# The order of a preparation that runs beside a recurrence: loads, centring and exponentials

## The edit

The shared function `preparation` is no longer used for the core's own tokens. A new function does the same operations for them, with another place for many of them. Before, piece i of 14 stood at place `PREPARE[i]`; now every operation names its place itself.

```diff
+def own_preparation(sem, const, scaled, at, uT, lora, gate, bonus_s, lent):
...
+    def load(sp, u):
+        for tile, block, loaded in ((k_s, B_RK[u], k_in), (v_s, B_RV[u], v_in), (r_s, B_R[u], r_in)):
+            sp.dma_start(tile, uT[block][:, PRE:N]).then_inc(loaded, 16)
+    def sync_start(sp):
+        load(sp, 0)
+        sp.dma_start(up_s, at["up_own"][0]).then_inc(up_in, 16)
+    def sync_place(sp, u, place):
+        if place == 9 and u + 1 < PAIRS:
+            sp.wait_ge(pe_prep.sem, pe_prep.value(u, "xg"))
+            sp.dma_start(up_s, at["up_own"][u + 1]).then_inc(up_in, 16)
+        if place == 15 and u + 1 < PAIRS:
+            for s in (dve_prep, pool_prep, pe_prep):
+                sp.wait_ge(s.sem, s.whole(u + 1))
+            load(sp, u + 1)
...
-    PREPARE = [0, 2, 3, 4, 5, 6, 7, 8, 9, 10, 11, 12, 13, 14]
-
     def walk(front, solve, turn, level, scan, prepare, prepared):
 
         def beside(m, place):
-            for piece, at_place in enumerate(PREPARE):
-                if m < PAIRS and at_place == place:
-                    prepare(m, piece)
+            if m < PAIRS:
+                prepare(m, place)
```

More of the change, by code:

```diff
@@ L521, in preparation, with pool_place, act_place, tanhs @@
     made.pool_waits = pool_waits
+    return made
+def own_preparation(sem, const, scaled, at, uT, lora, gate, bonus_s, lent):
+    C = DECAY_SCALE / 2
+    wd_s, ad_s, gd_s = lora
+    up_s, k_s, v_s, r_s, kk_s, t_s, sig_s, al_s, cum_s, kd_s, sq_s, er_s, midc_s, nrm_s, PR = (
+        lent[m] for m in ("up", "k", "v", "r", "kk", "t", "sig", "al", "cum", "kd", "sq", "er", "midc", "nrm", "PR"))
+    hs_s, id_s, ones_s = const.hs, const.id, const.ones
+    ea_s, eb_s = t_s, cum_s
+    up_in, k_in, v_in, r_in, exps_done, between_set = (
+        sem(m) for m in ("up_in", "k_in", "v_in", "r_in", "exps_done", "between_set"))
+    units = lambda names: [names] * PAIRS
+    dve_prep = Steps(sem("dve_prep"), units(
+        ["kkraw", "cum", "mid", "end", "centre", "before", "kfac", "clamp", "invert", "spread", "kk", "kb", "rb", "kka",
+         "xr", "xa", "bonus", "xb", "xk"]))
+    act_prep = Steps(sem("act_prep"), units(["sig", "square", "al", "norm", "g", "er", "vt", "ea", "eb"]))
+    pool_prep = Steps(sem("pool_prep"), units(["kdir"]))
+    pe_prep = Steps(sem("pe_prep"), units(["xw", "xa", "sumsq", "xg", "turnn", "turnv", "sumrb"]))
+    par_of, half_of = (lambda n, p: const.par[:, n, p:p + 1]), (lambda n, p: const.halves[:, n, p:p + 1])
+    side = lambda d: slice(d * TB, (d + 1) * TB)
+    chunks = lambda tile: tile[:, :].rearrange("p (c n) -> p c n", n=P)
+    each = lambda tile: tile[:, :].rearrange("p (d n) -> p d n", d=2)
+    twice = lambda tile: tile[:, 0:TB].unsqueeze(1).broadcast_to([P, 2, TB])
+    halves = [slice(c * P, (c + 1) * P) for c in range(CB)]
+    def load(sp, u):
[12 more added lines that the diff above has]
+            load(sp, u + 1)
+    def pool_place(pool, u, place):
+        if place == 5:
+            pool.wait_ge(dve_prep.sem, dve_prep.value(u, "kfac"))
+            pool_prep.done(pool.tensor_tensor(each(kd_s), each(kd_s), twice(k_s), ALU.mult), u, "kdir")
+    def act_place(act, u, place):
+        p = u
+        done = lambda ins, name: act_prep.done(ins, u, name)
+        pe_did = lambda name: act.wait_ge(pe_prep.sem, pe_prep.value(u, name))
+        dve_did = lambda name: act.wait_ge(dve_prep.sem, dve_prep.value(u, name))
+        def tanhs(tile, base):
+            for d in range(2):
+                ins = act.activation(tile[:, side(d)], PR[d], ACT.Tanh, scale=0.5, bias=half_of(base + d, p))
+            return ins
+        def exps(tile, srcs):
+            for d, (src, scale) in enumerate(srcs):
+                ins = act.activation(tile[:, side(d)], src[:, side(d)], ACT.Exp, scale=scale)
+            return ins
+        if place == 0:
+            if u:
+                act.wait_ge(dve_prep.sem, dve_prep.whole(u))
+                act.wait_ge(act_prep.sem, act_prep.whole(u))
+                act.wait_ge(pool_prep.sem, pool_prep.whole(u))
+            pe_did("xw")
+            done(tanhs(sig_s, W0), "sig")
+        if place == 1:
+            dve_did("kkraw")
+            done(act.activation(sq_s, kk_s[:, 0:TB], ACT.Square), "square")
+        if place == 2:
+            pe_did("xa")
+            done(tanhs(al_s, A0), "al")
+        if place == 4:
+            pe_did("xg")
+            done(act.activation(nrm_s[:, 0:TB // HD], PR[0][:, 0:TB // HD], ACT.Sqrt), "norm")
+            done(act.activation(gate[:, p, :], PR[1], ACT.Copy), "g")
+        if place == 6:
+            dve_did("before")
+            done(exps(er_s, ((cum_s, -C), (sig_s, C))), "er")
+        if place == 7:
+            pe_did("turnv")
+            done(act.activation(scaled.vt[:, p, SLOTS_PRE:NCH, :].rearrange("p a b -> p (a b)"), PR[0], ACT.Copy), "vt")
+        if place == 8:
+            done(exps(ea_s, ((sig_s, -C), (cum_s, C))), "ea")
+            act.wait_ge(act_prep.sem, act_prep.value(u, "ea"))
+            done(exps(eb_s, ((cum_s, C), (sig_s, -C))), "eb")
+            for tile in (scaled.mid, scaled.end):
+                act.activation(tile[:, p, :, :], tile[:, p, :, :], ACT.Exp, scale=-C).then_inc(exps_done, 1)
+    def dve_place(dve, u, place):
+        p = u
+        done = lambda ins, name: dve_prep.done(ins, u, name)
+        mine = lambda name: dve.wait_ge(dve_prep.sem, dve_prep.value(u, name))
+        act_did = lambda name: dve.wait_ge(act_prep.sem, act_prep.value(u, name))
+        pe_did = lambda name: dve.wait_ge(pe_prep.sem, pe_prep.value(u, name))
+        pool_did = lambda name: dve.wait_ge(pool_prep.sem, pool_prep.value(u, name))
+        loaded = 16 * (u + 1)
+        mid, end = (tile[:, p, :, :].rearrange("p d c -> p (d c)") for tile in (scaled.mid, scaled.end))
+        out = lambda name: scaled.own[:, p, "arbk".index(name), :, :]
+        if place == 0:
+            if u:
+                for s in (dve_prep, act_prep, pool_prep, pe_prep):
+                    dve.wait_ge(s.sem, s.whole(u))
+            dve.wait_ge(k_in, loaded)
+            done(dve.tensor_scalar(kk_s[:, 0:TB], k_s, par_of(K_K, p), None, ALU.mult), "kkraw")
+        if place == 1:
+            act_did("sig")
+            for c in range(2 * CB):
+                t = slice(c * P, (c + 1) * P)
+                ins = dve.tensor_tensor_scan(cum_s[:, t], ones_s[:, :], sig_s[:, t], 0.0, ALU.add, ALU.add)
+            done(ins, "cum")
+        if place == 2:
+            mine("cum")
+            done(dve.tensor_copy(midc_s[:, 0:2 * CB], chunks(cum_s)[:, :, P // 2 - 1]), "mid")
+            mine("mid")
+            done(dve.tensor_tensor(end, chunks(cum_s)[:, :, P - 1], midc_s[:, 0:2 * CB], ALU.subtract), "end")
+            dve.tensor_copy(mid, midc_s[:, 0:2 * CB])
+            mine("end")
+            done(dve.tensor_tensor(chunks(cum_s), chunks(cum_s), midc_s[:, 0:2 * CB].unsqueeze(2).broadcast_to([P, 2 * CB, P]),
+                                   ALU.subtract), "centre")
+        if place == 3:
+            act_did("al")
+            mine("centre")
+            done(dve.scalar_tensor_tensor(out=sig_s[:, :], in0=cum_s[:, :], scalar=-1.0, in1=sig_s[:, :],
+                                          op0=ALU.add, op1=ALU.subtract), "before")
+            done(dve.tensor_scalar(kd_s[:, :], al_s[:, :], half_of(K_A, p), const.ka1[:, p:p + 1], ALU.mult, ALU.add), "kfac")
+        if place == 5:
+            act_did("norm")
+            n = TB // HD
+            done(dve.tensor_scalar(nrm_s[:, 0:n], nrm_s[:, 0:n], 1e-12, None, ALU.max), "clamp")
+            mine("clamp")
+            done(dve.reciprocal(nrm_s[:, 0:n], nrm_s[:, 0:n]), "invert")
+            mine("invert")
+            done(dve.tensor_copy(t_s[:, 0:TB].rearrange("p (a c) -> p a c", c=HD),
+                                 nrm_s[:, 0:n].unsqueeze(2).broadcast_to([P, n, HD])), "spread")
+        if place == 6:
+            pe_did("turnn")
+            done(dve.tensor_tensor(kk_s[:, 0:TB], PR[0], kk_s[:, 0:TB], ALU.mult), "kk")
+        if place == 8:
+            pool_did("kdir")
+            pe_did("sumsq")
+            done(dve.tensor_tensor(sq_s, kd_s[:, side(0)], kd_s[:, side(1)], ALU.add), "kb")
+            mine("kb")
+            dve.wait_ge(r_in, loaded)
+            done(dve.scalar_tensor_tensor(out=sq_s, in0=r_s, scalar=const.rkh[:, p:p + 1], in1=sq_s, op0=ALU.mult, op1=ALU.mult),
+                 "rb")
+        if place == 9:
+            mine("kk")
+            done(dve.scalar_tensor_tensor(out=each(al_s), in0=each(al_s), scalar=1.0, in1=twice(kk_s), op0=ALU.add, op1=ALU.mult),
+                 "kka")
+            act_did("er")
+            done(dve.tensor_tensor(out("r"), r_s.unsqueeze(1).broadcast_to([P, 2, TB]), each(er_s), ALU.mult), "xr")
+        if place == 10:
+            act_did("ea")
+            done(dve.scalar_tensor_tensor(out=out("a"), in0=twice(kk_s), scalar=-1.0, in1=each(ea_s),
```

(69 more changed lines are left out.)

## What the kernel has to compute

```python
w_log = -softplus(-(w0 + tanh(wd) @ w_up)) - 0.5
decay = exp(-exp(w_log))
a = sigmoid(a0 + ad @ a_up)
g = sigmoid(gd) @ g_up
kk = k * k_k;  kk = kk / max(sqrt(sum(kk * kk)), 1e-12)
k_dir = k * (1 + (a - 1) * k_a)
for each direction:
    S = S * w_t + (S a_t) b_t^T + v_t k_t^T      # a_t = -kk, b_t = kk * a
    y_t = S r_t
bonus = sum(r * mean over directions(k_dir) * r_k) * v
```

## Where the time went without the edit

| | |
|---|---|
| time, median of 3 runs | 974.14 us (973.29 to 974.57) |
| the profiled execution's own time | 978.28 us |
| its span, slowest core (core 1) | 976.4 us |
| spans of all cores | 961.0 to 976.4 us |
| mean granted TensorE clock of core 1 | 0.937 |
| busy, TensorE matmuls | 870.5 us, 89% |
| busy, VectorE | 573.8 us, 59% |
| busy, ScalarE | 385.6 us, 39% |
| busy, GpSimd | 200.4 us, 21% |

### Profiler output for the unedited kernel

The page is one execution under the profiler, slowest core; times in us unless marked ns, Lnnn a source line. Parts: engine busy times, 40 slices in busy tenths (PEclk is TensorE's granted clock), DMA queues, the critical chain, the costliest instruction groups (busy, mean ns, idle before and its releaser), DMA issues. The chain is left out here.

```text
span 976.4 us, 16812 instructions; the slowest of 8 cores (961.0 to 976.4 us)
## 1 busy us (share of the span) xinstructions
PE 870.5 (89%) x6646; PEld 804.3 (82%) x6646; DVE 573.8 (59%) x1086; ACT 385.6 (39%) x708; POOL 200.4 (21%) x393
## 2 busy tenths in 40 slices
PE   5999989999388978799899999888999799999995
PEld 4899988989164557788888888888999699999995
DVE  5833584777563146666855654317677776666443
ACT  4512452534230434455333223216454554544431
POOL 4311130222500334243433543100000200000001
PEclk9999997999689988898999999967999799999998
DMA  6515241432400120221121110303656266666551
GB/s 164 150 43 150 102 127 62 139 115 74 124 1 24 30 73 24 55 49 31 30 53 30 30 21 16 138 1 109 197 171 193 88 188 178 184 184 183 180 178 44
DMA packets 58585, 95.99 MB, mean 98 GB/s; under 512 B 26854, under 2 KB 34630, under 8 KB 58380
## 3 DMA queue, kind: packets, MB, share of 16 engines
q1 hardware_dynamic: 58124, 93.86, 32.6%
q0 software_dynamic: 384, 1.07, 0.4%
HBM read 81.65 MB, written 12.47 MB: 96 GB/s over the span
## 5 line engine op out<-in xcount | busy, mean ns | idle before, releaser
L87 PE MATMUL fi_b<-fi_h_hi,fi_whi 128*128 128x256 f32 x480 | 140.1, 292 | 9.1 <-DVE fi_h_lo L2135 9.1
L87 PE MATMUL pr_u_ps<-pr_h_hi,pr_whi 128*128 128x258 f32 x456 | 135.0, 296 | 6.0 <-DVE pr_wlo L847 5.0
L87 PE MATMUL fi_b<-fi_h_hi,fi_wlo 128*128 128x256 f32 x480 | 138.4, 288 | 0.0
L87 PE MATMUL fi_b<-fi_h_lo,fi_whi 128*128 128x256 f32 x480 | 138.3, 288 | 0.0
L87 PE MATMUL pr_u_ps<-pr_h_lo,pr_whi 128*128 128x258 f32 x456 | 130.4, 286 | 0.0
L87 PE MATMUL pr_u_ps<-pr_h_hi,pr_wlo 128*128 128x258 f32 x456 | 130.3, 286 | 0.0
L2125 DVE TENSOR_TENSOR fi_wlo<-spare,fi_whi 128x1024 fp32r<-128x1024 f32 (+1 forms) x100 | 119.3, 1197 | 12.9 <-ACT fi_whi L2029 9.8
L2029 ACT ACTIVATE fi_whi<-spare 128x1024 fp32r<-128x1024 f32 (+1 forms) x100 | 103.2, 1034 | 27.7 <-PE fi_b L87 22.9
L87 PEld LDWEIGHTS fi_b<-fi_h_hi,fi_whi 128*128 128x128 f32 x480 | 94.7, 197 | 10.4 <-issue 5.8
L87 PEld LDWEIGHTS pr_u_ps<-pr_h_hi,pr_whi 128*128 128x128 f32 x456 | 88.0, 193 | 9.0 <-DVE pr_wlo L847 4.4
L87 PEld LDWEIGHTS fi_b<-fi_h_hi,fi_wlo 128*128 128x128 f32 x480 | 94.9, 198 | 0.0
(11 more groups left out here) (335 smaller groups left out, 1988.2 us busy)
## 6 DMA issues: line engine op xcount, KB each, us to landing
spare<-w_rest SPq DMA_DIRECT2D x92, 512.0 KB, 4.0
pr_w<-w_in SPq DMA_DIRECT2D x21, 512.0 KB, 5.0
uT<-branches SPq DMA_DIRECT2D x9, 512.0 KB, 3.0
pp_work<-xT SPq DMA_DIRECT2D x16, 258.0 KB, 4.0
blocks_a<-rf_abk SPq DMA_DIRECT2D x12, 256.0 KB, 2.4
spare<-w_rest SPq DMA_DIRECT2D x8, 384.0 KB, 3.9
blocks_a<-rw_abk SPq DMA_DIRECT2D x8, 256.0 KB, 2.4
rf_abk<-uT SPq DMA_DIRECT2D x13, 128.0 KB, 2.5
```

The lines of the kernel that those rows point to most:

```text
L87: mm = pe.matmul(out, w[a](k), x[b](k), start=start and k == 0 and part == 0, stop=stop and k == kt - 1 and part == 2)
```

## Timing with the edit

Run time went down by 0.72%.

| | before | after |
|---|---|---|
| median of 6 runs, beside each other | 975.4 us (973.29 to 978.92) | 969.26 us (966.67 to 1036.77) |
| ratio | | 0.9928, 95% interval 0.9903 to 0.9953 |
| span of the slowest core in the profiled execution | 976.4 us | 965.1 us |
| mean span of the eight cores in it | 968.5 us | 960.3 us |

In two of the six executions of the kernel after, one die ran at a lower clock (1026.28 and 1036.77 us); the ratio leaves them out, and the median of the other four is 967.6 us. The kernel is 0.7% faster, about 7 us.

The account below looks back on a forecast made before the run. It took in-order TensorE, waiting on small preparation products, as the bound: 9.4 us of waits and 5 us of clock gained, 2 us against, about -12 us, all on the path. Predicted 962 us, between 953 and 971.

Parts of the forecast that it names:

- v's load issued ahead is worth 2.7 us: Four pairs: loads issued a pair ahead remove TensorE's wait for v, 4.8 us, or 2.7 us on core 3.
- The wait for the sum of r times k, 5.2 us, goes, because kb and rb get a place two steps ahead: TensorE's three waits for the product summing r times k, 5.2 us, with VectorE behind, were expected to go entirely.
- the centring leaves the crowded half of the pair: Centring moves two VectorE operations from each pair's crowded second half into the first, where VectorE idles; no separate size.
- Half of the waits for ScalarE's copies of Z and VectorE's copies of the last level goes, 1.5 us: Last-level waits: 1.7 us for VectorE's copies, 1.3 us for ScalarE's copies of Z; half expected gone, counted as 1.5 us.
- 2 us against it for VectorE's adds to X, behind the scan: First half of each pair: VectorE's adds to X now stand behind scan and centring; 2 us set against the gain.
- The strongest way to the other side: Scan waits for ScalarE's tanh, holding TensorE 4 us in each of four pairs: 978 us; slower by over 0.2%, chance 0.05.
- The clock gives 5 us back: From 365 to 495 us, 14 us is lost to TensorE's granted clock; 5 expected back, since smaller waits remain.
- the waits: forecast 9.4 us less: TensorE's waits in the changed stretch: 2.7 for v, 5.2 for r times k, 1.5 for last-level copies, 9.4 us together.

## Looking back

### Why the prediction was right on the side and too large in its size

Predicted were 962 us, between 953 and 971; measured 969.3 us as the median of six executions and 967.6 us of the four that the ratio uses, so the range held. The forecast change was -12 us and the measured one about -7 (0.9928 times 975.4).

The main cause of the gain: TensorE, which runs in order, waits less for VectorE and for one transfer in the four pairs of rounds that hold the preparation (124.3 us before, 114.6 after, mean of the cores in one execution each), and its granted clock rises with it. Of these 9.7 us, 3.4 us is less idle time, and 6.3 us is that the same products took less time at the higher clock. What lets VectorE keep up is that its products for r and a now stand at places 9 and 10, in a stretch in which VectorE would wait for TensorE, and not right ahead of the copies that the last level waits for. With these two products alone put at place 11 again, right ahead of those copies, the four pairs took 126.1 us, TensorE waited 2.16 us for VectorE's last-level copies in each pair instead of 0.96, and the gain was gone (ratio to before 1.0007). With the loads alone put back it was gone too (122.9 us, 1.0027), and the loads alone, on the old order, gave 2.2 us of the four pairs and no measurable time (0.9998). Neither part by itself is the gain.

Step by step:

- "v's load issued ahead is worth 2.7 us". Right: 2.9 us of waits, mean of the cores, went to none. That this is worth its own length was not right: moved alone, the loads gave nothing that could be measured.
- "The wait for the sum of r times k, 5.2 us, goes, because kb and rb get a place two steps ahead". The size was right (5.0 to 0.4 us as the mean of the cores), the reason wrong. With kb, rb, the sum and the bonus put back to their old places in the new order, it waited 0.7 us, and the kernel was faster still (0.9889). What had made rb late is, by the rows, VectorE's work in front of it. In the kernel before, the centring and the shifted sum took up to 1.8 and 1.6 us there instead of 0.7 each, wherever GpSimd's products for the recurrence ran beside them, and in the one pair without such lengthening TensorE did not wait for rb. No run tests this by itself. That the centring leaves the crowded half of the pair, as predicted, fits it; that it also gets away from GpSimd was not foreseen.
- "Half of the waits for ScalarE's copies of Z and VectorE's copies of the last level goes, 1.5 us". Wrong in sum. The wait for the copies of Z went from 1.2 to 0 us as the mean of the cores, but that for VectorE's copies of the last level from 1.6 to 3.8 us, where the bonus (0.41 us) now stands in front of them (read from the rows; the run that moved the bonus back moved kb and rb too, and brought the wait to 0.7 us). I had read that wait as one that any relief of VectorE shortens; it depends on what stands right ahead of those copies. These two together rose by 1.0 us.
- What I did not see at all: k_dir on GpSimd, now right behind kfac, runs beside VectorE's copy that spreads the norms, which takes 1.13 us in the first pair instead of 0.29. TensorE's wait for that copy grew from 0.8 to 3.2 us; with k_dir started behind kk it fell to 0.9 us, and the four pairs by 2.1 us.
- "2 us against it for VectorE's adds to X, behind the scan". No wait of TensorE for these adds is listed in the kernel after. The strongest way to the other side, ScalarE's tanh holding the scan and with it TensorE, did not come about.
- "The clock gives 5 us back". It gave more: the part of the four pairs lost to the granted clock fell from 12.7 to 6.2 us.

So the mis-sized term is the waits: forecast 9.4 us less, with 2 us against it, measured 3.4 us less idle time (15.1 to 11.7). The clock gave back more than forecast, hence -9.7 us in the four pairs where I had -12; that the total came out as near as this is partly luck, as one error made up for some of the other. Outside the four pairs the mean core lost 1.0 us ahead of the recurrence and 1.2 us behind it and gained 0.8 us in the last six pairs, which leaves 8.2 us in the two profiled executions; over all comparable executions the slowest core gained 7 us. Whether the parts outside the changed code were chance stays open, as each is one execution. Open, too, is how much of a ratio of 1.0094, measured with the centring, all exponentials and the products for r and a late, comes from the four pairs: in its profiled execution they took 123.1 us, and its other executions were up to 11 us longer.

The clock's part moved the same way as the idle time in every kernel made from the kernel after: 3.5 us lost in the four pairs at 8.7 us of idling, 4.4 at 10.8, 6.2 at 11.7, and 9.5 to 11.6 at 15.6 to 18.4. It is no function of the sum alone: with the transfers late in the new order TensorE idled for 17.8 us and lost 9.5 us, in the kernel before it idled for 15.1 us and lost 12.7. In the kernel before, a stretch of 5 us at a clock of 0.50, the lower of its two levels, came behind 4.8 us of waiting for v, and another, at 445 to 450 us, behind 5 us in which TensorE was idle for 1.6. The Trainium skill's page "TensorE: Matmul & The Clock Gate", section "A second HAM failure mode: psum-queue depth-cycling", tells of a kernel in which frequent small idle times between groups of matmuls make the clock swing; the trace agrees, with waits of 0.8 us at the longest in the 5 us ahead of the second of these stretches.

### What to carry to other kernels

Where engines run in order, list for each wait of the busiest engine what the engine it waits for does right before the awaited operation, and move exactly that away; here 1.4 us of VectorE's products in that spot, in each of four pairs, cost the whole gain, and the same products in a stretch in which VectorE waited did not hold TensorE. A load moved ahead pays only as far as the other engines are ready too, so try such parts together before dropping one that shows nothing alone. And before and after a reordering, look at which operations of VectorE and GpSimd run side by side: here a copy of 0.29 us became one of 1.13 by the change, and the centring, which had taken up to 1.8 us, took 0.7.

### What the runs showed of the hardware that I had not expected

After the recurrence all eight cores run the same code with nearly the same idle time, but not at the same clock. The 60 us from the end of the last level of the tenth pair, kernel after, on cores 3 and 6:

```profile
core 3: us, PE busy (x) PEld busy (x) DVE busy (x) ACT busy (x) POOL busy (x), PEclk, DMA share, GB/s
628.20:688.20 60.00, 53.17 (x348) 52.70 (x348) 32.02 (x57) 27.06 (x47) 0.00 (x0) 0.74 0.33 98
```

```profile
core 6: us, PE busy (x) PEld busy (x) DVE busy (x) ACT busy (x) POOL busy (x), PEclk, DMA share, GB/s
624.10:684.10 60.00, 52.88 (x398) 52.05 (x399) 36.16 (x63) 29.99 (x52) 0.00 (x0) 0.91 0.37 116
```

TensorE is idle for 6.8 and 7.1 us, the granted clock is 0.74 and 0.91, which is 15.6 and 5.4 us lost to it, and core 6 ends its part behind the recurrence 5.9 us earlier (330.0 and 335.9 us). In the kernel before, three cores lost under 7 us here, in the kernel after one. Over the whole part behind the recurrence the cores of the kernel before took 329.6 to 338.0 us, 8.4 us apart with 24.6 to 26.1 us of idle time. So the time of a core holds some 8 us that no instruction of the change decides, more than the change itself, and the profile of a single core could have shown a gain of 2 us (core 0: 961.0 to 959.0) or of 16 us (core 6: 970.2 to 954.1), or a loss of 3 us (core 7: 961.9 to 965.1).

The same is true ahead of the recurrence. In the profiled executions of three kernels (the transfers back, the products for r and a late, k_dir later) two cores of the eight began the recurrence at 358.8 to 359.8 us, with 46 to 50 us lost to the clock until then; the other cores of all nine kernels lost 19 to 28 us there and began it at 344.8 to 357.1 us. None of that code was changed, so part of what separates the ratios of these runs may come from it.
